# One-hot matrices of a mixture-of-experts scatter: the weighted half made by ScalarE instead of VectorE

### What does this kernel compute?

```python
sv, si = lax.top_k(sc, PEER_TOPK)
cand = (sv[:, :, 0, :, None] + sv[:, :, 1, None, :]).reshape(PEER_BLOCK, PEER_HEADS, PEER_TOPK * PEER_TOPK)
cv, ci = lax.top_k(cand, PEER_TOPK)
i1 = jnp.take_along_axis(si[:, :, 0], ci // PEER_TOPK, axis=-1)
i2 = jnp.take_along_axis(si[:, :, 1], ci % PEER_TOPK, axis=-1)
e = i1 * PEER_KEYS + i2
g = jax.nn.softmax(cv, axis=-1)
h = jnp.einsum('thkd,td->thk', u[e], tb).astype(jnp.float32)
a = (jax.nn.gelu(h, approximate=False) * g).astype(tb.dtype)
return jnp.einsum('thk,thkd->td', a, v[e])
```

### What does the change do?

`second` is no longer made by VectorE with one instruction per token (is_equal, then times g), but by ScalarE with two: the distance |i2 - iota|, then Relu(g - g * distance), which is g where the distance is 0 and 0 where it is 1 or more. The second pass waits on a semaphore for the first. The negated weights that it needs as a scale are one more copy per hot tile. ScalarE makes its groups by the same tables, within the router part one after each eviction. `first` stays on VectorE.

```diff
-        turned = sb("c_turned", [P, HOT, 3, P])
+        turned = sb("c_turned", [P, HOT, 4, P])
...
-        firsts, seconds = sem("c_firsts"), sem("c_seconds")
+        firsts, distances, seconds = sem("c_firsts"), sem("c_distances"), sem("c_seconds")
...
                         nc.vector.tensor_tensor(first[c % DEEP], iota[:, None, :].to_broadcast([P, QUAD, P]),
                                                 turned[:, q, 0, tok:tok + QUAD, None].to_broadcast([P, QUAD, P]), ALU.is_equal).then_inc(firsts, 1)
-                        for k in range(QUAD):
-                            last = nc.vector.tensor_scalar(second[c % DEEP][:, k], iota[:], turned[:, q, 1, tok + k:tok + k + 1], turned[:, q, 2, tok + k:tok + k + 1], ALU.is_equal, ALU.mult)
-                        last.then_inc(seconds, 1)
...
+                made = [0]
+
+                def second_hots(n):
+
+                    for c in range(made[0], made[0] + n):
+                        q, tok = c * QUAD // P, c * QUAD % P
+                        if tok == 0:
+                            act.wait_ge(turned_done, q + 1)
+                        if c >= DEEP:
+                            act.wait_ge(spread_done, c - DEEP + 1)
+                        for k in range(QUAD):
+                            last = nc.scalar.activation(second[c % DEEP][:, k], iota[:], ACT.Abs, scale=-1.0, bias=turned[:, q, 1, tok + k:tok + k + 1])
+                        last.then_inc(distances, 1)
+                        act.wait_ge(distances, c + 1)
+                        for k in range(QUAD):
+                            last = nc.scalar.activation(second[c % DEEP][:, k], second[c % DEEP][:, k], ACT.Relu,
+                                                        scale=turned[:, q, 3, tok + k:tok + k + 1], bias=turned[:, q, 2, tok + k:tok + k + 1])
+                        last.then_inc(seconds, 1)
+                    made[0] += n
...
                             if w >= 16 - among(j):
                                 take(1, BESIDE)
+                                second_hots(1 if w - 16 + among(j) < WITHIN[j + 1] else 0)
...
-                        nc.scalar.activation(flat(turned[:, q]), ps[:, TURN, 0:3 * P], ACT.Copy).then_inc(turned_done, 1)
+                        nc.scalar.activation(flat(turned[:, q, 0:3]), ps[:, TURN, 0:3 * P], ACT.Copy)
+                        nc.scalar.activation(turned[:, q, 3], ps[:, TURN, 2 * P:3 * P], ACT.Copy, scale=-1.0).then_inc(turned_done, 1)
...
                         back(t, n)
                         take(WOVEN[i][n])
+                        second_hots(MADE[i][n])
...
                         moved_x(i - 1)
+                        second_hots(BEFORE.get(i, 0))
                         queries(i - 1)
...
                         front(t + 1, 0)
+                    second_hots(AFTER.get(i, 0))
```

### What did one profiled run look like?

How to read it: one execution, slowest core, us unless ns; L and a number is a source line. 1 busy time by engine, 2 the same in 40 slices (tenths; PEclk the granted TensorE clock), 3 DMA queues, 4 the chain that set the end, 5 groups by cost and what they waited for, 6 DMA issues and landing times.

```text
span 3558.9 us, 43487 instructions
## 1 busy us (share of the span) xinstructions
PE 3307.1 (93%) x14507; PEld 1962.7 (55%) x14516; DVE 2673.0 (75%) x5143; ACT 715.1 (20%) x1331; POOL 1497.0 (42%) x1116
## 2 busy tenths in 40 slices
PE   9769998986888899999899999999999999999997
PEld 7436788984456667577644444444444444444443
DVE  2555888845358769787589998887888777888888
ACT  3542112215122324453100000000010000000001
POOL 0000487710222778887133444443444433434442
PEclk8989998988999999999999999999999999999998
DMA  9987699955887779888899999999999999999997
GB/s 360 416 336 285 225 401 399 402 178 184 320 305 269 201 195 200 179 178 197 284 417 392 417 383 417 410 412 398 418 410 396 377 396 399 390 402 400 398 413 286
DMA packets 465463, 1196.03 MB, mean 336 GB/s; under 512 B 195672, under 2 KB 257800, under 8 KB 386568
## 3 DMA queue, kind: packets, MB, share of 16 engines
q0 software_dynamic: 149776, 679.68, 49.9%
q1 hardware_dynamic: 183472, 495.29, 36.8%
q10 hardware_dynamic: 132048, 19.01, 3.5%
HBM read 1124.51 MB, written 70.39 MB: 336 GB/s over the span
## 4 chain that ended last, share of the span: by engine, by line
PE 33%; DVE 11%; issue 3%; DMA 3%; DVEq 0%; POOL 0%; ACT 0%; POOLq 0%; ACTq 0%
PE k_ps L2663 17%; PE k_ps L2649 16%; DVE k_yacc L2413 5%; DVE d_ring L2399 4%; DMA d_ring<-peer_uv,d_idx 3%; DVE k_acc L2413 0%; DVE d_a L2421 0%; DVE d_qacc L2431 0%; DVE e_topi L2451 0%; DVE d_aw L2408 0%; POOL d_ring L2361 0%; DVE e_top L2446 0%; DVE e_sc L2448 0%; DVE e_ci L2451 0%; DVEq L2415 0%
## 5 line engine op out<-in xcount | busy, mean ns | idle before, releaser
L2361 POOL DMA_INDIRECT d_ring<-peer_uv,d_idx x512 | 692.6, 1353 | 1000.5 <-DVEq L2415 896.9
L2649 PE MATMUL k_ps<-k_xd,k_ring 128*128 128x512 f32 x2016 | 887.2, 593 | 7.9 <-DMA k_ring<-u_blocks 5.6
L2399 DVE SCALAR_TENSOR_TENSOR d_ring<-d_ring,k_xn 128x1024 f32<-128x1024 f32 x512 | 608.5, 1221 | 61.9 <-DMA d_ring<-peer_uv,d_idx 39.4
L2649 PEld LDWEIGHTS k_ps<-k_xd,k_ring 128*128 128x128 f32 x2016 | 383.5, 190 | 491.6 <-issue 485.0
L1687 POOL DMA_INDIRECT G<-c_cellg,c_cell x256 | 437.2, 1708 | 102.6 <-issue 80.9
L2663 PE MATMUL k_ps<-k_ring,d_a 128*128 128x512 f32 x1024 | 452.8, 595 | 11.5 <-DVE d_a L2421 11.1
L2663 PE MATMUL k_ps<-d_v,d_a 128*128 128x512 f32 x1024 | 450.0, 593 | 2.9 <-DVE d_qacc L2431 2.2
L2413 DVE SCALAR_TENSOR_TENSOR k_acc<-d_ring,d_aw,k_acc 128x1024 f32<-128x1024 f32 x256 | 328.9, 1285 | 45.8 <-DVE k_acc L2413 29.7
L2413 DVE SCALAR_TENSOR_TENSOR k_yacc<-d_ring,d_aw,k_yacc 128x1024 f32<-128x1024 f32 x256 | 329.0, 1285 | 37.0 <-DVE k_yacc L2413 25.4
L2663 PEld LDWEIGHTS k_ps<-k_ring,d_a 128*128 128x128 f32 x1024 | 195.0, 191 | 259.9 <-issue 258.1
L2663 PEld LDWEIGHTS k_ps<-d_v,d_a 128*128 128x128 f32 x1024 | 194.1, 190 | 249.6 <-issue 244.7
(11 more groups left out here) (420 smaller groups left out, 4219.6 us busy)
## 6 DMA issues: line engine op xcount, KB each, us to landing
c_chunk<-wq SPq DMA_DIRECT2D x128, 512.0 KB
k_ring<-u_blocks SPq DMA_DIRECT2D x128, 512.0 KB, 17.1
s_kc<-sb_kT SPq DMA_DIRECT2D x32, 1024.0 KB, 13.7
s_vc<-sb_v SPq DMA_DIRECT2D x32, 1024.0 KB, 10.8
c_chunk<-w_m SPq DMA_DIRECT2D x64, 512.0 KB
k_ring<-v_blocks SPq DMA_DIRECT2D x64, 512.0 KB, 9.8
d_gb<-G SPq DMA_DIRECT2D x32, 1024.0 KB
d_v<-v_blocks SPq DMA_DIRECT2D x64, 512.0 KB
```

Source lines behind the costliest of these rows:

```text
L2361: pool.indirect_dma_start(out=ring[:, b], out_offset=None, in_=a["peer_uv"], in_offset=bass.IndirectOffsetOnAxis(ap=idx8[par][:, b:b + 1], ...
L2399: last = nc.vector.scalar_tensor_tensor(ring[:, b, 0:D], ring[:, b, 0:D], 1.0, xn[T % 2][:], ALU.mult, ALU.mult, accum_out=h[:, bass.ds(co ...
L2649: last = nc.tensor.matmul(ps[:, HB + x % 2, :], ub[j][:, k], xd[:, k].rearrange("p t q -> p (t q)"), start=(k == 0), stop=(k == KC - 1))
```

### How long did it take before?

| | before |
|---|---|
| median of 3 runs | 3560.57 us (3558.2 to 3565.62) |
| profiled execution, its time / its span | 3560.57 us / 3558.9 us |
| busy: TensorE, weight loads, VectorE, ScalarE, GpSimd | 3307.1, 1962.7, 2673.0, 715.1, 1497.0 us |
| mean granted clock of TensorE | 0.964 |

### Did it help?

Change in run time: +0.73%.

| | before | after |
|---|---|---|
| median, first comparison | 3563.12 us (3558.2 to 3565.98, 5 runs) | 3586.19 us (3581.17 to 3598.83, 5 runs) |
| profiled execution, its time / its span | 3560.57 / 3558.9 us | 3574.67 / 3573.0 us |
| busy: TensorE, VectorE, ScalarE | 3307.1, 2673.0, 715.1 us | 3305.6, 2608.5, 883.6 us |
| mean granted clock of TensorE | 0.964 | 0.968 |

The change made the kernel slower: ratio 1.0073, 95% interval 1.0053 to 1.0092. That is 19 to 33 us on 3563 (the medians lie 23 us apart), and the prediction had +5.

The account below looks back on a forecast made before the run. VectorE was taken to set the pace in the attention parts and TensorE in the router parts. 3560.6 - 12 (attention gain) + 17 (router loss) gave about 3566 us, range 3545 to 3586; slower by over 0.2% had 0.47.

Parts of the forecast that it names:

- 17 us lost in the router parts: Router parts: TensorE's step grows because ScalarE's group does not fit; 12, 12 and 9 steps, less one each stage, lose 17 us.
- 12 gained in the attention parts: Attention parts: 17 groups leave VectorE's path ahead of the suffix chain's last link, at most 20 us, counted as 12 us gain.
- a group of 2.4 us: ScalarE, router part: eight activations of about 0.29 us and one drain between passes, not fitting its idle 1.61 us.
- the step grows by about 0.7 us: Router part: TensorE's 2.68 us step grows by about 0.7 us, since the next product waits for the eviction.
- A copy of queries on every fourth step: Router part: the step was said to grow by more than 0.7 us where the query copy falls, no size given.
- one step of 2.68: Router parts: one TensorE step of slack in each stage, taken off the 12, 12 and 9 lengthened steps.
- The rival that was named: Router parts unchanged if narrow activations start 0.20 us apart (group 1.7 us); attention gain 14 us, 3547 us; faster 0.36.

### Why was the prediction wrong?

The forecast was slower, by 5 us (3566 from 3561): 17 us lost in the router parts, 12 gained in the attention parts. The direction was right, and so was the mechanism of the loss: ScalarE's longer step slows TensorE through the eviction. Both terms were mis-sized, and both in the same direction: the change cost 0.73%, 19 to 33 us, and the median of 3586.2 us lies just above the range, which ended at 3586. In the attention parts the mechanism was incomplete too: the forecast did not ask how much room ScalarE has in each link of the chain.

**Main cause.** In the router part TensorE's step is 2.68 us: one chunk of query products and one group of one-hot products. ScalarE evicts the group, and TensorE can't go more than one group ahead of that. With a group to make after each eviction, ScalarE's step is 3.65 us, and TensorE falls into that rhythm. The three router parts grew from 50.4, 50.4 and 51.1 us to 62.0, 61.3 and 58.5. With these 33 groups back on VectorE they took 50.4, 50.4 and 51.1 us again and the kernel 3534 us beside 3549 of before; with only these 33 on ScalarE the three took 62.0, 61.4 and 58.5 and the kernel 3582 us beside the same 3549.

**The loss: 17 forecast, 29.9 measured.** The step that failed is the price of a group, "a group of 2.4 us", and with it "the step grows by about 0.7 us". The profile after prices it so: the first pass, one column operand, takes 0.388 us an instruction and starts its successor after about 0.29, as estimated. The second has two column operands, scale and bias: 0.479 us, its successor after 0.39. A group is 1.27 + 1.56 = 2.83 us, and a step of ScalarE 3.65, which is 0.97 more than TensorE's 2.68.

Two things come on top. A copy of queries on every fourth step adds 0.49 (4.14 - 3.65); the forecast named it without a price. The issue of the store of G on every eighth adds 0.72 (4.37 - 3.65, from the evictions at 1378.02 and 1382.39 us), as ScalarE waits out its own last eviction there; the forecast did not have it. On the average that is 3.65 + 0.12 + 0.09 = 3.86 us, and the 33 evictions with a group behind them were 3.86 us apart in the profile. So the step grew by 1.18 us and not by 0.7: 33 x 1.18 is 39 us. 29.9 were measured, so some 3.0 us of each stage were slack; in each of the three, TensorE's first five groups still came 2.68 us apart. The forecast had allowed one step of 2.68: that part was about right.

The estimate had taken an instruction with a bias column alone as the price of both passes. The Trainium skill, ScalarE: Activation LUTs, section "What ACT_TABLE_LOAD costs", gives 186 ns plus 0.833 ns an element for an activation, about 93 ns more for each pointer operand, and an overlap of about 93 ns between neighbours. For 128 elements that would be 386 and 479 ns, an estimate from that page; the trace, with 388 and 479, agrees. So does the overlap: the successor started about 100 and 90 ns before the listed end.

**The gain: 12 forecast, 3.8 measured.** The forecast took 1.16 us off VectorE's path per link and cut the sum from 20 to 12 us for ScalarE's longer step, without working out from rows how long ScalarE is idle in each link. That is the step that failed here. VectorE did become free, but ScalarE turned into the next limit in the shorter links. In the profile before, ScalarE stood idle before its exponential (L1977) in four successive links of the second stage until VectorE's sum came; the brackets give how long:

```profile
1455.58 1.02 ACT L1977 ACTIVATE k_ring<-k_ps 128x1024 f32<-128x1024 f32 x1 [4.24 <-DVE c_past L1747]
1463.66 1.02 ACT L1977 ACTIVATE c_soft<-k_ps 128x1024 f32<-128x1024 f32 x1 [3.08 <-DVE c_past L1747]
1470.77 1.02 ACT L1977 ACTIVATE k_ring<-k_ps 128x1024 f32<-128x1024 f32 x1 [2.11 <-DVE c_past L1747]
1480.72 1.02 ACT L1977 ACTIVATE k_ring<-k_ps 128x1024 f32<-128x1024 f32 x1 [4.26 <-DVE c_past L1747]
```

A group on ScalarE is 2.83 us. The two links with 4.24 and 4.26 us of room shortened from 9.28 to 8.24 us and from 9.95 to 8.93, nearly VectorE's 1.16. The one with 3.08 stayed (8.07 to 8.00), and the one with 2.11 grew from 7.11 to 7.66. In that last one VectorE's instruction of the next link (L1755) now waits for ScalarE's logarithm (L1986):

```profile
1468.47 1.22 DVE L1747 TENSOR_TENSOR c_past<-c_past,k_ring 128x1024 f32<-128x1024 f32 x1
1471.11 1.22 DVE L1755 SCALAR_TENSOR_TENSOR k_ring<-k_ps,k_ring 128x1024 f32<-128x1024 f32 x1 [1.42 <-ACT k_ring L1986]
```

A link of ScalarE, with its exponential, eviction, group and the three functions of the next link, is 7.66 us there (1463.33 to 1470.99). In the first stage a link in which ScalarE makes two groups went from 8.92 to 10.50 us, and that stage's attention part gained nothing (75.5 us before, 76.5 after). With the first pass left out (one instruction a token, a wrong G, a group of 1.55 us, which fits into all four) the same links took 8.25, 7.05, 6.66 and 8.93 us and the attention parts 12.8 us less than before: about the gain that had been forecast, at a group length that the kernel doesn't have. All these lengths are of one profile each; with the router's groups alone on ScalarE, the attention parts, which that leaves as they were, came out 1.2 us shorter than before in all, so the 3.8 us are good to about that much.

**The rival that was named** (a group nearly fits into the 1.61 us that ScalarE was idle, and the kernel is faster at 3547 us) was a right statement about a condition that isn't met: it wanted narrow activations to start 0.20 us apart, and they start 0.29 and 0.39 apart. With the first pass left out, 1.55 us a group, the router parts kept their 50.4 to 51.1 us and the kernel took 0.996 of before.

**A threshold, not a price per group.** With every second router group back on VectorE, 17 left on ScalarE, the router parts took 50.4, 50.4 and 51.1 us. The kernel took 3541 us beside 3549. So as long as ScalarE's mean step is under TensorE's 2.68 us, a group costs the router part nothing. Above it the loss is the excess less the slack; that is worked out above for the one length of 3.86 us, and no other was tried.

**Left open.** With the 33 router groups back on VectorE and the 31 others on ScalarE the kernel was timed at 0.9951 of before (0.9932 to 0.997), a gain of 11 to 24 us, while its profile shows 5.3 us in these stages. In that one profile the stretch from ScalarE's last copy of `c_mT`, just behind these stages, to the end took 1835.6 us, in that of before 1846.0; TensorE's wait of about 10 us for VectorE in the dense loop, which the other profiles have, is missing there. Whether that always goes with this variant or with that execution wasn't tried. It doesn't bear on the loss of the change, which the router parts show by themselves.

### What carries over to other kernels?

When work moves to an engine that looks idle (20% over the span, 19 of 50 us in the stage), compare its step with the step of the engine that sets the pace, at the place where the two are coupled: room for 1.6 us a step is no room for 2.8, whatever the busy share says. Price the instruction with the operands that it will have; two narrow activations with three column operands cost 0.68 us a token here where VectorE's single one let its successor start after 0.26. Look at the room link by link: a mean hides that two of four links have it and two don't. And before giving such a change up, split it by place: with the 31 groups outside the router's products on ScalarE the kernel was faster (0.9951 of before, a part of it unexplained), with the 33 beside them slower (1.0073).

### What did the runs show of the hardware?

A 128 x 128 activation took 0.301 us without a column operand (the exponential of the softmax), 0.388 with a bias column and 0.479 with bias and scale columns. So a column operand adds about 0.09 us, though the three functions differ too. The elements are only some 0.11 us of it, an estimate from copies out of PSUM that took 0.490 us for 384 elements and 0.597 for 512. And where the kernel has ScalarE issue a DMA after the end of its own eviction, ScalarE stood idle for 0.47 us, of which the issue takes 0.40:

```profile
1378.02 1.03 ACT L1948 ACTIVATE c_spread<-k_ps 128x512 f32<-128x512 f32 x1
1379.08 0.40 ACTq L1953 DMA_DIRECT2D G<-c_spread  x1
...
1379.52 1.28 ACT L1967 ACTIVATE k_ring<-c_iota,c_turned 128x128 f32<-128x128 f32 x4 [0.47 <-ACT c_spread L1948]
```
